# Gathered part of the sample attention: who fetches, who evicts, and the forced blocks fetched once

**Trace summary.** The page is one execution under the profiler, slowest core; times in us unless marked ns, Lnnn a source line. Parts: engine busy times, 40 slices in busy tenths (PEclk is TensorE's granted clock), DMA queues, the critical chain, the costliest instruction groups (busy, mean ns, idle before and its releaser), DMA issues. The chain is left out here.

```text
span 3572.1 us, 54006 instructions
## 1 busy us (share of the span) xinstructions
PE 3078.1 (86%) x20876; PEld 2801.2 (78%) x20876; DVE 1471.2 (41%) x3114; ACT 1012.4 (28%) x2117; POOL 97.8 (3%) x70
## 2 busy tenths in 40 slices
PE   5979799567999788999989797985689986999998
PEld 4966577446999688999989565864489986999997
DVE  3235577213663314333232555761164632143422
ACT  1223356101233213222222334550022331222221
POOL 1000000000000001000010000000000010010000
PEclk7967799756998757999989668995589987689998
DMA  5320065332332302333332103643323322123321
GB/s 143 103 77 13 30 189 178 100 86 75 83 95 78 130 1 60 95 89 91 88 75 61 75 12 100 182 145 88 89 77 89 92 70 105 42 60 93 92 86 57
DMA packets 446471, 311.69 MB, mean 87 GB/s; under 512 B 49238, under 2 KB 432540, under 8 KB 445700
## 3 DMA queue, kind: packets, MB, share of 16 engines
q1 hardware_dynamic: 427028, 292.62, 27.6%
q10 hardware_dynamic: 19200, 15.74, 1.6%
HBM read 297.58 MB, written 19.55 MB: 89 GB/s over the span
## 5 line engine op out<-in xcount | busy, mean ns | idle before, releaser
L309 PE MATMUL pg<-act_hi,w_lo 128*128 128x260 f32 x3072 | 633.2, 288 | 40.5 <-DVE act_lo L380 11.5
L281 DVE TENSOR_TENSOR w_lo<-w_raw,w_hi 128x1024 fp32r<-128x1024 f32 x296 | 368.5, 1245 | 715.7 <-ACT w_hi L274 714.7
L309 PE MATMUL pg<-act_hi,w_hi 128*128 128x260 f32 x3072 | 627.0, 286 | 0.0
L309 PE MATMUL pg<-act_lo,w_hi 128*128 128x260 f32 x3072 | 626.8, 286 | 0.0
L309 PEld LDWEIGHTS pg<-act_hi,w_lo 128*128 128x128 f32 x3072 | 483.5, 192 | 45.0 <-issue 31.3
L309 PEld LDWEIGHTS pg<-act_lo,w_hi 128*128 128x128 f32 x3072 | 482.3, 192 | 0.0
L309 PEld LDWEIGHTS pg<-act_hi,w_hi 128*128 128x128 f32 x3072 | 482.0, 192 | 0.0
L274 ACT CAST w_hi<-w_raw 128x1024 fp32r<-128x1024 f32 x296 | 308.4, 1042 | 251.6 <-PE pg L309 141.8
L1257 DVE COPY pair<-pg 64x256 f32<-64x256 f32 x512 | 218.5, 427 | 113.6 <-PE pg L1345 61.8
L1345 PE MATMUL pg<-pair,w 128*128 128x256 f32 x1024 | 263.5, 380 | 0.0
L1257 ACT COPY pair<-pg 64x256 f32<-64x256 f32 x512 | 186.4, 364 | 175.6 <-PE pg L1327 99.9
(11 more groups left out here) (432 smaller groups left out, 4375.6 us busy)
## 6 DMA issues: line engine op xcount, KB each, us to landing
ring<-in_cache_kv SPq DMA_DIRECT2D x512, 128.0 KB, 2.3
w_raw<-in_w_ffn_in SPq DMA_DIRECT2D x88, 512.0 KB, 3.7
w_raw<-in_w_in SPq DMA_DIRECT2D x80, 512.0 KB, 3.8
cmem<-in_cache_mem SPq DMA_DIRECT2D x16, 1024.0 KB, 12.6
w_raw<-in_w_ffn_out SPq DMA_DIRECT2D x32, 512.0 KB, 3.8
sel<-in_cache_kv SPq DMA_DIRECT2D x240, 64.0 KB, 2.1
sel<-in_cache_kv ACTq DMA_DIRECT2D x240, 64.0 KB, 2.2
win<-in_cache_win SPq DMA_DIRECT2D x16, 512.0 KB, 5.3
```

The costliest lines, as they stand in the source:

```text
L281: e.tensor_tensor(w_lo[:, v % 2, :], w_raw[:, v % RING, :], w_hi[:, v % 2, :].bitcast(F32), ALU.subtract).then_inc(w_ready, 1)
L309: mm = e.matmul(pg[:, ts, h, 0:wd], w[:, v % 2, wk], x[:, k0 + k, at:at + wd], start=first and k == 0 and n == 0, stop=last and k == kn - ...
```

**Starting point.**

- device time, median of 3 runs: 3568.15 us (3563.1 to 3577.74)
- the profiled execution, its own time: 3573.91 us
- its span in the trace: 3572.1 us
- mean granted PE clock over the span: 0.843 of full speed
- PE busy: 3078.1 us (86%)
- DVE busy: 1471.2 us (41%)
- ACT busy: 1012.4 us (28%)
- fetches of `sel` on SP, on ACT: 240, 240

**Task.**

```python
forced = (jb == 0) | (jb == jq) | (jb == jq - 1)
score = where(future, SEL_NEG, where(forced, SEL_FORCE, p_s))
_, idx = lax.top_k(score, 16)                       # per sample and group
kg = ksb[bi, gi, idx]; vg = vsb[bi, gi, idx]        # gathered keys and values
logit_s = einsum(q, kg) * scale + bias
p_sel = masked_softmax(logit_s)
o_s = einsum(p_sel, vg)
o = g0 * o_c + g1 * o_s + g2 * o_w                  # compressed, selected, window branches
```

**Modification.** ACT keeps the fetches of group 1 and the four exponentials; the exponentials are placed inside its rows of fetches, ahead of the fetch with the number given (`exps_in`). All evictions of key halves go to DVE, one copy behind the other, with one semaphore. DVE also takes the four copies that end the window branch. Blocks 13 and 14 (the forced ones) are fetched by group 0 alone, into tile 7, and both groups read them there; so group 1 fetches 13 blocks. Block 12, alone in its tile, moves to tile 6, which now has 64 rows where tile 7 had them. The columns of the scores stay as they were.

```diff
+                def sel_rows(t):
+                    return P if t != 6 else 64
+                def sel_cols(t):
+                    return t * P if t < 7 else 832
+                def sel_group(t, g):
+                    return g if t < 7 else 0
-                def gather(e, b, g):
+                def gather(e, b, g, mid=None, mid_at=0):
...
-                    row = 8 * g + b
+                    row, count = 8 * g + b, 15 - 2 * g
...
-                    for k in range(15):
-                        e.dma_start(sel[k % 2 * 64:k % 2 * 64 + 64, place[b % 4], k // 2, g, :], rows_kv[bass.ds(start[k], 64), :]).then_inc(sel_in[b], 16)
+                    for k in range(count):
+                        if mid is not None and k == mid_at:
+                            mid()
+                        tile, half = (k // 2, k % 2) if k < 13 else (7, k - 13)
+                        e.dma_start(sel[half * 64:half * 64 + 64, place[b % 4], tile, g, :], rows_kv[bass.ds(start[k], 64), :]).then_inc(sel_in[b], 16)
...
                         def ktile(b, hh):
-                                e.wait_ge(sel_in[b], 480)
+                                e.wait_ge(sel_in[b], 448)
                             if m:
-                                e.wait_ge(kev[0], m)
-                                e.wait_ge(kev[1], m)
+                                e.wait_ge(kev, m)
...
                         def kscore(b, hh):
-                            e.wait_ge(kev[0], m + 1)
-                            e.wait_ge(kev[1], m + 1)
+                            e.wait_ge(kev, m + 1)
...
                     def _(e):   # ACT
-                        e.wait_ge(exp62, 1)
-                        e.copy(s62[:]..., pg[0:16, 0, 1, 256:320]).then_inc(s62_s, 1)
-                        e.wait_ge(w_tr, 1)
-                        e.copy(pwT[:]..., pg[:, 0, 0, 0:256])
-                        e.copy(new8[:], pg[0:NB, 0, 0, 256:320]).then_inc(w_ev, 1)
-                        e.wait_ge(ocw_s, 1)
-                        e.copy(o_cw[:]..., pg[:, 0, 1, 0:64]).then_inc(ocw_k, 1)
...
-                        gather(e, 0, 1)
-                        gather(e, 1, 1)
-                        for b in range(NB):
-                            for m in range(2 * b, 2 * b + 2):
...
-                                e.copy(stag[m % 4][0:HD, 0:w], pg[0:HD, 0, 0, 0:w]).then_inc(kev[0], 1)
-                            if b % 2:
-                                exps(b // 2)
-                            if b + 2 < NB:
-                                gather(e, b + 2, 1)
+                        exps_in = {3: (0, 0), 5: (1, 4), 7: (2, 6)}
+                        for b in range(NB):
+                            q, k = exps_in.get(b, (None, 0))
+                            gather(e, b, 1, None if q is None else lambda q=q: exps(q), k)
+                        exps(NQ - 1)
...
                     def _(e):   # DVE
-                        e.wait_ge(s62_s, 1)
+                        e.wait_ge(exp62, 1)
+                        link(e.tensor_copy(s62[:]..., pg[0:16, 0, 1, 256:320]))
+                        e.wait_ge(w_tr, 1)
+                        e.tensor_copy(pwT[:]..., pg[:, 0, 0, 0:256])
+                        e.tensor_copy(new8[:], pg[0:NB, 0, 0, 256:320]).then_inc(w_ev, 1)
...
                         bias(0)
+                        e.wait_ge(ocw_s, 1)
+                        e.tensor_copy(o_cw[:]..., pg[:, 0, 1, 0:64]).then_inc(ocw_k, 1)
...
                         def keep(q):
-                            e.tensor_copy(psT[:, q % 2]...[:, 0:112], pa[1][:, 0:112])
-                            e.tensor_copy(psT[0:64, q % 2, 7, :], pa[1][0:64, 112:128])
+                            e.tensor_copy(psT[:, q % 2]...[:, 0:96], pa[1][:, 0:96])
+                            e.tensor_copy(psT[0:64, q % 2, 6, :], pa[1][0:64, 96:112])
+                            e.tensor_copy(psT[:, q % 2, 7, :], pa[1][:, 112:128])
...
-                                e.tensor_copy(stag[m % 4][HD:P, 0:w], pg[HD:P, 0, 1, 0:w]).then_inc(kev[1], 1)
+                                e.tensor_copy(stag[m % 4][0:HD, 0:w], pg[0:HD, 0, 0, 0:w])
+                                e.tensor_copy(stag[m % 4][HD:P, 0:w], pg[HD:P, 0, 1, 0:w]).then_inc(kev, 1)
```

More of the change, by code:

```diff
@@ L1279, in build @@
                 rows_kv = A["cache_kv"].rearrange("l n t (a k) g d -> a l (n t) (k g d)", a=2)[1, L]
-                def gather(e, b, g):
+                def sel_rows(t):
[5 more added lines that the diff above has]
+                def gather(e, b, g, mid=None, mid_at=0):
                     if b == 0:
                         e.wait_ge(gidx_s, 1)
-                    row = 8 * g + b
-                    _, start = nc.values_load_multi_w_load_instructions(chosen_i[row:row + 1, 0:15], engines=(e.engine,))
+                    row, count = 8 * g + b, 15 - 2 * g
+                    _, start = nc.values_load_multi_w_load_instructions(chosen_i[row:row + 1, 0:count], engines=(e.engine,))
                     if b == 1:
@@ L1426, in ktile @@
                             if hh == 0:
-                                e.wait_ge(sel_in[b], 480)
+                                e.wait_ge(sel_in[b], 448)
                             if m:
-                                e.wait_ge(kev[0], m)
-                                e.wait_ge(kev[1], m)
-                            for t in range(4):
-                                tt = 4 * hh + t
-                                rows = P if tt < 7 else 64
+                                e.wait_ge(kev, m)
+                            for t in range(4 * hh, 4 * hh + 4):
+                                rows, c0 = sel_rows(t), sel_cols(t) - 512 * hh
                                 for g in range(2):
-                                    mm = e.transpose(pg[:, 0, g, t * P:t * P + rows], sel[0:rows, place[b % 4], tt, g, 0:P], ident[0:rows, 0:rows])
+                                    mm = e.transpose(pg[:, 0, g, c0:c0 + rows], sel[0:rows, place[b % 4], t, sel_group(t, g), 0:P], ident[0:rows, 0:rows])
                             mm.then_inc(kturn, 1)
@@ L1455, in pturn @@
                             for t in range(8):
-                                w = P if t < 7 else 64
-                                e.transpose(pa[1][0:w, t * 16:(t + 1) * 16], sl[:, t * P:t * P + w], ident[0:16, 0:16])
+                                w, c0 = sel_rows(t), sel_cols(t)
+                                e.transpose(pa[1][0:w, t * 16:(t + 1) * 16], sl[:, c0:c0 + w], ident[0:16, 0:16])
                             e.transpose(pa[1][0:NB, 128:144], newq[:, q % 2, :], ident[0:16, 0:16]).then_inc(q_tr, 1)
@@ L1469, in values @@
                                     for t in range(8):
-                                        rows = P if t < 7 else 64
-                                        mm = e.matmul(out[:, at_b], sel[0:rows, place[b % 4], t, g, P + g * HD:P + (g + 1) * HD],
+                                        rows = sel_rows(t)
+                                        mm = e.matmul(out[:, at_b], sel[0:rows, place[b % 4], t, sel_group(t, g), P + g * HD:P + (g + 1) * HD],
                                                       psT[0:rows, q % 2, t, j * 8 + g * 4:j * 8 + g * 4 + 4], start=False, stop=t == 7, skip_group_check=True)
@@ L1503, in _ @@
                         e.copy(pcT[:].rearrange("p t r -> p (t r)"), pn[:, 1, 128:256]).then_inc(w_ev, 1)
-                        e.wait_ge(exp62, 1)
-                        e.copy(s62[:].rearrange("p q s -> p (q s)"), pg[0:16, 0, 1, 256:320]).then_inc(s62_s, 1)
-                        e.wait_ge(w_tr, 1)
-                        e.copy(pwT[:].rearrange("p t r -> p (t r)"), pg[:, 0, 0, 0:256])
-                        e.copy(new8[:], pg[0:NB, 0, 0, 256:320]).then_inc(w_ev, 1)
-                        e.wait_ge(ocw_s, 1)
-                        e.copy(o_cw[:].rearrange("p b h -> p (b h)"), pg[:, 0, 1, 0:64]).then_inc(ocw_k, 1)
                         def exps(q):
@@ L1617, in _ @@
                         bias(0)
+                        e.wait_ge(ocw_s, 1)
+                        e.tensor_copy(o_cw[:].rearrange("p b h -> p (b h)"), pg[:, 0, 1, 0:64]).then_inc(ocw_k, 1)
                         def read(q):
@@ L1637, in keep @@
                                 e.wait_ge(q_pv, q - 1)
[L1638 to L1639 removed]
+                            e.tensor_copy(psT[:, q % 2].rearrange("p t r -> p (t r)")[:, 0:96], pa[1][:, 0:96])
+                            e.tensor_copy(psT[0:64, q % 2, 6, :], pa[1][0:64, 96:112])
+                            e.tensor_copy(psT[:, q % 2, 7, :], pa[1][:, 112:128])
                             e.tensor_copy(psT[0:NB, q % 2, 8, :], pa[1][0:NB, 128:144]).then_inc(q_ev, 1)
```

11 lines of the change are left out of this document (4 added, 7 removed).

**Estimate beforehand.** The bound was ACT's queue, where fetches and evictions stand in line. Gains of 87.1 less 21.2, 0.6 and 0.4 made 64.9, with the clock 73: from 3568 to 3495 us, range 3468 to 3520.

**Outcome.** The kernel now needs 1.7% less time.

The changed kernel takes 3513.26 us (median of 4 runs, 3495.37 to 3521.59) against 3567.11 us before (4 runs, 3563.1 to 3577.74): a ratio of 0.9831, 95% interval [0.9811, 0.985]. The profiled execution took 3514.31 us (span 3512.5), the one of before 3573.91 (span 3572.1).

What follows compares the result with a forecast made beforehand.

Steps and rivals of the forecast that it cites:

- The late start: ACT's group 1 fetches no longer wait behind the `o_cw` copy, so PE's first transposes start earlier; gain 25.9 us.
- The stalls: PE's waits before scores for ACT's late evictions shrink to 0.83 us each; gain 61.2 us over both layers.
- The evictions in a row: DVE's second copy of each key half lengthens PE's chain between transposes and scores; cost 21.2 us over both layers.
- Small moves: An extra `keep` copy per pair costs 0.6 us; window-branch copies changing engine cost 0.4 us.
- The exponentials inside the fetches: ACT's fetches queued behind a pair's exponential stay hidden by PE's work, 11 us to spare at sample 3; cost nothing.
- The clock: PE runs 3 of 8 blocks at 2.4 GHz in every pair; gain 8 us taken, ends -10.1 and +30.2.
- the low clock: Rival: longer gaps before scores keep PE at 1.2 GHz, everything else as forecast; 3513 us, chance 0.17.
- The shared generator: Rival: SP's and ACT's fetches go one after another at 0.73 us each; slower, 3614 us, chance 0.02.
- The rival of the bare copies: Rival: fetches are the true bound, PE's waits stay and second copies come on top; slower, 3590 us, chance 0.02.
- the exponentials held up nothing: Rival: exponentials delay the fetches of samples 3, 5 and 7, giving back 52 us; 3547 us, chance 0.05.

Runs made afterwards that it cites:

- e2: Kernel before the change, with only the four copies that end the window branch moved from ACT to DVE; 3531.14 us, ratio 0.9886.
- e7: e1 with ACT evicting group 0's half again, its fetches in short runs between evictions and 16 behind the exponential; 3476.51 us, ratio 0.9735.
- e5: Changed kernel with the 64-row tile moved back to last place (same kernel as e1), in five more executions; 3488.83 us, ratio 0.9774.
- e8: e1 plus an unused PE product of 352 columns between a half's transposes and its scores; 3471.49 us, ratio 0.9733.
- e10: e7 plus an unused PE product of 176 columns between a half's transposes and its scores; 3451.38 us, ratio 0.9665.
- e11: e10 plus three unused products of 448 columns behind a pair's last scores, where PE waits for the softmax; 3451.66 us, ratio 0.9671.
- e1: Changed kernel with the 64-row tile moved back to last place in transposes and value products; 3486.05 us in a single execution.

**Why the prediction was right, and where it was off.**

- *The late start*: right. 13.03 us of 13.42 went, 0.39 is left, and the fetches start at 666.5 on both queues. `e2` shows it alone.
- *The stalls*: right. No score product behind an eviction waits over 1.49 us; the gap of about 1.5 us released by DVE is there. The 61.2 us are a matter of what stood in the queue, as `e7` shows: ACT evicts without lateness when its fetches come in runs of three.
- *The evictions in a row*: 21.2 us forecast. `e7` against `e5` puts the gap at 0.57 us more each, 18 us in 32 gaps; 3 us too dear.
- *Small moves*: `keep` is right. PE waits 0.65 us for `psT` where the kernel with the tile last has 0.58, 0.07 a pair, 0.6 in all. But the step priced only the extra copy. That the same edit puts the 64-row tile second-last in PE's own sequence was not priced at all, and it costs 6.2 us directly.
- *The exponentials inside the fetches*: right at nothing. Sample 3's fetches on ACT were out 14.2 us before PE wanted them and landed some 2.2 us after their issue, 12 us to spare where 11 had been worked out.
- *The clock*: **this is the step that failed.** It said that each pair would do as the undisturbed last pair had, 24 high blocks for 12, +8 us. There were 8 (4 x 0.84 = 3.4 us lost). The sum then reads 64.9 - 3.4 - 6.2 = 55.3, against 57.2 us measured in the stages; the 1.9 us between them fit the cheaper evictions. With the tile's place taken back (`e5`: 30 high blocks, 18 x 0.84 = +15.1) it reads 64.9 + 15.1 = 80.0 against 81.9. So the reasoning on waits was right to 2 us; the tile's place, which it left out, moved the kernel from some 6 us under the forecast (`e5`, 3488.83) to 18 over it, most of that through the clock.
- *The rivals*: the low clock came, and its 3513 was met, but by luck, for two terms cross in it: it took 10.1 us off for the clock, where 3.4 were lost to the clock and 6.2 to the short tile. Its reason, that longer gaps keep PE low, is not enough: `e5` has the same gaps and rises. The shared generator falls: ACT put out 39 fetches in 31.30 us while SP put out 44 in 33.50, side by side, or 33.7/83 = 0.41 us for each; one after the other at 0.73 they would take 60. The lock that the Trainium skill names (Perfetto Trace Analysis, section DMA Instruction — HWDGE) costs nothing that can be seen between these two queues; a lock held for less than 0.41 us a fetch is not excluded by this. The rival of the bare copies falls with the waits, and the exponentials held up nothing.

**What to carry to other kernels.**

An engine that both evicts and issues DMAs should issue them in short runs between its evictions: here the wait was made by the row of DMAs, and moving the evictions away paid for the same cure with 0.57 us each. When a layout is rearranged, look at the order in which PE now meets tiles of different shape, and count its blocks at either clock, before and after; here the place of one tile cost a quarter of what the change could give (ratio 0.9831 for 0.9774). Where a short gap on PE's chain can't be closed, filling it with a product may be worth more than leaving PE idle, as it was in `e8` and `e10`; in `e11`, behind the scores, it was worth nothing.

**What the hardware showed that was not expected.**

- A 64-row tile between full ones costs PE time that it doesn't cost as the last one: 2.14 against 1.95 us for 8 transposes at 1.2 GHz, 1.29 against 1.14 at 2.4, and 2.05 against 1.96 for 16 value products, although those sequences have the same number of instructions.
- The clock did not follow from the instructions alone: the same kernel (`e1` and `e5`) had 36 high blocks in one execution and 30 in another, and pairs with the same instructions differ within one. The four executions of the kernel after had granted clocks of 0.845 to 0.852 and times of 3521.59 to 3495.37 us.
- A product whose result nobody uses, in gaps of 0.8 or 1.5 us, made the kernel faster by 17 us (`e8` against `e5`, of the same session) and 25 us (`e10` against `e7`, medians of two sessions).
- The high clock was lost ahead of the value products and not within them: in `e11` it was up at the transposes of the probabilities, fell 0.3 to 0.6 us before the first value product, and stayed at 0.50 through 8.5 us of value products with PE hardly idle.
